# Recurrence of block one: products of two row halves into two banks, the dense steps between them taken out, visits merged

**Profiler page.** How to read it: one execution, slowest core, us unless ns; L and a number is a source line. 1 busy time by engine, 2 the same in 40 slices (tenths; PEclk the granted TensorE clock), 3 DMA queues, 4 the chain that set the end, 5 groups by cost and what they waited for, 6 DMA issues and landing times.

```text
span 3754.7 us, 51352 instructions
## 1 busy us (share of the span) xinstructions
PE 3466.1 (92%) x21663; PEld 2351.4 (63%) x21663; DVE 1478.9 (39%) x2488; ACT 571.3 (15%) x1091; POOL 488.0 (13%) x440
## 2 busy tenths in 40 slices
PE   8999999999999877777777769999999999999999
PEld 5877777775545322232322238744588888888888
DVE  5567777776313100000000024572133364554532
ACT  2122322222203000000000023201100010431000
POOL 2310110000000000000000000033000000455511
PEclk9999999999999999999999989999999999999999
DMA  4311111114043899999999986245333322223421
GB/s 121 90 48 54 54 54 53 51 52 149 24 168 149 358 421 422 422 422 421 420 420 420 419 287 160 76 111 119 89 112 112 113 68 90 79 90 124 151 104 72
DMA packets 322844, 672.81 MB, mean 179 GB/s; under 512 B 43276, under 2 KB 228022, under 8 KB 269781
## 3 DMA queue, kind: packets, MB, share of 16 engines
q1 hardware_dynamic: 313301, 635.31, 46.9%
q0 software_dynamic: 8768, 30.42, 2.2%
q10 hardware_dynamic: 576, 4.19, 0.3%
HBM read 639.58 MB, written 47.05 MB: 183 GB/s over the span
## 4 chain that ended last, share of the span: by engine, by line
PE 41%; SPq 23%; issue 1%; DMA 1%; DVE 1%; ACT 0%; POOLq 0%; POOL 0%; DVEq 0%; ACTq 0%
SPq L2211 23%; PE stream_bank L2800 20%; PE stream_bank L2705 7%; PE stream_bank L3466 5%; PE stream_bank L2703 2%; PE experts_run_bank L2257 1%; PE stream_bank L3266 1%; DMA whole_big<-in_expert_w_down 1%; PE stream_bank L3329 1%; PE stream_bank L3353 1%; PE experts_run_bank L2277 0%; PE stream_bank L2589 0%; PE stream_bank L3340 0%; ACT whole_big L2571 0%; DMA whole_big<-results 0%
## 5 line engine op out<-in xcount | busy, mean ns | idle before, releaser
L2800 PE MATMUL stream_bank<-whole_big 128*128 128x256 f32 x3584 | 782.8, 380 | 0.8 <-DVE whole_big L3937 0.6
L2800 PEld LDWEIGHTS stream_bank<-whole_big 128*128 128x128 f32 x3584 | 678.1, 190 | 97.6 <-issue 4.2
L2257 PE MATMUL experts_run_bank<-whole_big 128*64 128x512 f32 x2048 | 488.8, 624 | 171.0 <-DMA whole_big<-in_expert_w_gate 100.2
L332 PE MATMUL first_bank<-whole_big 128*128 128x256 f32 x2240 | 538.7, 390 | 0.0
L2257 PEld LDWEIGHTS experts_run_bank<-whole_big 128*64 128x64 f32 x2048 | 170.8, 143 | 487.5 <-issue 487.3
L332 PEld LDWEIGHTS first_bank<-whole_big 128*128 128x128 f32 x2240 | 414.7, 191 | 90.4 <-issue 30.1
L2851 DVE TENSOR_TENSOR whole_big<-stream_bank,whole_big 128x256 f32<-128x256 f32 x292 | 119.3, 421 | 424.0 <-PE stream_bank L2800 423.7
L2705 PE MATMUL stream_bank<-whole_big 128*128 128x512 f32 x640 | 278.8, 594 | 0.0
L2322 DVE TENSOR_TENSOR whole_big<-whole_big,experts_run_bank 128x512 f32<-128x512 f32 x16 | 11.0, 687 | 642.8 <-PE experts_run_bank L2257 642.8
L2277 PE MATMUL experts_run_bank<-whole_big 128*64 128x512 f32 x1024 | 230.0, 596 | 35.2 <-DMA whole_big<-in_expert_w_down 22.9
L2705 PEld LDWEIGHTS stream_bank<-whole_big 128*128 128x128 f32 x640 | 120.2, 190 | 145.5 <-issue 145.0
(11 more groups left out here) (483 smaller groups left out, 3669.6 us busy)
## 6 DMA issues: line engine op xcount, KB each, us to landing
whole_big<-in_expert_w_gate SPq DMA_DIRECT2D x128, 1024.0 KB, 27.8
whole_big<-in_expert_w_up SPq DMA_DIRECT2D x128, 1024.0 KB, 29.5
whole_big<-in_expert_w_down SPq DMA_DIRECT2D x128, 1024.0 KB, 26.6
whole_big<-in_w_in SPq DMA_DIRECT2D x110, 1024.0 KB, 5.8
whole_big<-in_w_out SPq DMA_DIRECT2D x16, 1024.0 KB, 7.4
whole_big<-in_w_out SPq DMA_DIRECT2D x8, 2048.0 KB, 12.8
gates_two<-whole_big SPq DMA_DIRECT2D x40, 256.0 KB, 8.1
whole_big<-gates_two POOLq DMA_DIRECT2D x40, 256.0 KB, 3.0
```

The costliest lines, as they stand in the source:

```text
L332: mm = pe.matmul(self.place(m), weights[:, k, :], left[:, k, :], start=(k == 0), stop=(k == 7))
L2257: mm = pe.matmul(bank[self.half(h), :], self.x_T[:, PARTS * q + k, self.half(h)], self.ring[slot][:, k, :], start=(q == 0 and k == 0), sto ...
L2800: mm = pe.matmul(self.place[m % 3], weights[:, k, :], left[:, k, :], start=(k == 0), stop=(k == self.k - 1))
```

**Timings so far.**

- time, median of 3: 3753.78 us (3753.25 to 3754.87)
- profiled execution, its span: 3754.7 us
- TensorE (PE) busy: 3466.1 us, 92%
- VectorE (DVE) busy: 1478.9 us, 39%
- ScalarE (ACT) busy: 571.3 us, 15%
- 64x64 score products, L836: 1280 instructions, 48.1 us, mean 221 ns
- chain that ended last: PE 41%, DMA queue of the expert weights 23%

**Computes.**

```python
def rwkv7_scan(r, decay, k, v, a, b):
    def step(S, inp):
        rt, wt, kt, vt, at, bt = inp
        sa = jnp.einsum('bhvk,bhk->bhv', S, at)
        S = S * wt[:, :, None, :] + sa[..., None] * bt[:, :, None, :] + vt[..., None] * kt[:, :, None, :]
        return S, jnp.einsum('bhvk,bhk->bhv', S, rt)
    _, y = lax.scan(step, S0, xs)          # 512 tokens, S is 64x64 for each of 16 heads
...
def first_block(...):
    proj = rms_norm(h, norm_mix) @ w_in
    y_conv = conformer_conv(conv_val, conv_gate, ...)
    y_rwkv = rwkv7_time_mix(rwkv_cols, ...)
    h = h + concatenate([y_conv, y_rwkv]) @ w_out
    h = h + hierarchical_moe(rms_norm(h, norm_ffn), ...)
```

**Change tried.** The PSUM banks become one tensor, and a "part" (half of a bank's columns) is addressed beside the bank. Products that read row half 0 and row half 1 into the same partitions now go to two banks, next to each other in the tensor, so that `settle` and its dense step are gone; those steps are done with the rest of their slot. The evictions read both banks in one instruction through a strided access pattern. The A0 visit has both score products and half of the k-a scores; the other half comes with the first level. MT, Q, most of Y and F are issued in one visit (M), the dense steps of M and F follow it. Y's last products are a visit by themselves. The products of chunk 0 in H and Q and those of chunks 0 and 7 in MT, which are not used, are left out.

```diff
@@ -685,19 +685,21 @@
-        bank = s.banks()
+        banks = s.ps("banks", [P, BANKS * T])
+        bank = [banks[:, i * T:(i + 1) * T] for i in range(BANKS)]
         dense.start(s, bank[0:2])
...
         dense.left, dense.left_sums = (u11, u12, u21, u22), (us1, us2, us4)
-        R = bank[2:8]
+        PLACES = (2, 5, 6, 3, 4, 7)
+        R = [bank[i] for i in PLACES]
         fold = W[:, 0:32]
...
                  "score", "turned", "tokens", "nt", "t_init", "levelled", "w_mm", "w_ev", "tm_mm", "tt_mm", "tm_ev", "tt_ev",
...
                  "f_mm", "state", "y_mm", "y_ev", "norm_mm", "centred", "y_sq", "var", "root", "pair_done",
@@ -721,6 +723,28 @@
+        def half_blk(x, part, c):
+            at = (part * 4 + c // 2) * C
+            return x[(c % 2) * C:(c % 2) * C + C, at:at + C]
+        def half_chan(x, part, c, h):
+            at = (part * 4 + c // 2) * C
+            return x[h * C:(h + 1) * C, at:at + C]
+        def two_halves(first, part):
+            at = PLACES[first]
+            return banks[:, at * T:(at + 2) * T].rearrange("p (b k t) -> p b k t", b=2, t=C)[:, :, 4 * part:4 * part + 4, :]
+        def by_heads(x):
+            return x.rearrange("p (h k t) -> p h k t", h=2, t=C)
+        def by_odd(x):
+            return x.rearrange("p (k b t) -> p b k t", b=2, t=C)
+        def wide_heads(mask):
+            return mask.unsqueeze(1).unsqueeze(1).broadcast_to([P, 2, NC // 2, C])
         def chunks(x):
@@ -831,9 +854,14 @@
-                def score(to, lhs, rhs, h):
+                def score(to, part, lhs, rhs):
+                    for c, h in by_chunk:
+                        mm = pe.matmul(half_blk(to[h], part, c), chan(lhs, c, h), chan(rhs, c, h), start=True, stop=True)
+                    mm.then_inc(sem["score"], 1)
+                def score_head(h):
                     for c in range(NC):
-                        mm = pe.matmul(blk(to, c, h), chan(lhs, c, h), chan(rhs, c, h), start=True, stop=True)
+                        mm = pe.matmul(half_blk(R[4], h, c), chan(k_c, c, h), chan(a_c, c, h), start=True, stop=True)
                     return mm
@@ -858,6 +886,7 @@
                         wait("t_init", 2 * j + 2)
+                        wait("tokens", 4 * j + 2)
                     if l < LEVELS - 1:
@@ -927,39 +956,32 @@
-                    def settle(mm, name):
-                        settled.did(mm)
-                        fill(name, 1)
-                        settled.wait()
                     r = r_c[j % 2]
...
                         wait("mt_ev", j)
+                        wait("q_ev", j)
                         wait("state", 7 * j)
-                    score(R[0], b_c, a_c, 0)
-                    settle(score(R[1], a_c, b_c, 0), "A0")
-                    score(R[0], b_c, a_c, 1).then_inc(sem["score"], 1)
-                    score(R[1], a_c, b_c, 1).then_inc(sem["score"], 1)
+                    score((R[0], R[3]), 0, b_c, a_c)
+                    score((R[0], R[3]), 1, a_c, b_c)
+                    if j:
+                        wait("g_ev", j)
+                    settled.did(score_head(0))
                     fill("A0")
...
                         wait("y_ev", j)
-                        wait("q_ev", j)
                     turn(R[2], a_c)
-                    turn(R[3], bh_c)
+                    turn(R[1], bh_c)
                     fill("A1")
-                    if j:
-                        wait("g_ev", j)
-                    settle(score(R[4], k_c, a_c, 0), "A2")
-                    score(R[4], k_c, a_c, 1).then_inc(sem["score"], 1)
                     if j:
...
                     level_w(j, 0)
+                    settled.wait()
+                    score_head(1).then_inc(sem["score"], 1)
                     fill("L0")
                     level_t(j, 0)
-                    wait("tokens", 4 * j + 2)
                     turn(R[3], kh_c)
@@ -970,12 +992,9 @@
                     level_t(j, 1)
-                    wait("tokens", 4 * j + 3)
-                    score(R[3], b_c, r, 0)
                     wait("tokens", 4 * j + 4)
-                    settle(score(R[4], k_c, r, 0), "L1b")
-                    score(R[3], b_c, r, 1).then_inc(sem["score"], 1)
-                    score(R[4], k_c, r, 1).then_inc(sem["score"], 1)
+                    score((R[3], R[4]), 0, b_c, r)
+                    score((R[3], R[4]), 1, k_c, r)
                     fill("L1b")
@@ -1006,7 +1025,7 @@
                     wait("tt_ev", 5 * j + 5)
-                    for c, h in by_head:
+                    for c, h in by_chunk[2:]:
                         mm = pe.matmul(tok(R[2], c, h), blk(Tt, c, h), tok(a_t, c, h), start=True, stop=True)
@@ -1018,46 +1037,34 @@
                     wait("h_ev", j + 1)
-                    for odd in range(2):
-                        for c, h in by_parity[odd]:
-                            mm = pe.matmul(chan(R[0], c, h), tok(H, c, h), tok(bh_t, c, h), start=True, stop=True)
-                        if odd:
-                            mm.then_inc(sem["mt_mm"], 1)
-                        for c, h in by_parity[odd]:
-                            mm = pe.matmul(chan(R[3], c, h), tok(H, c, h), blk(rbT, c, h), start=True, stop=True)
-                        if odd:
-                            mm.then_inc(sem["q_mm"], 1)
-                        else:
-                            settle(mm, "M")
+                    for c, h in by_chunk[2:-2]:
+                        pe.matmul(half_chan(R[3 * (c % 2)], 0, c, h), tok(H, c, h), tok(bh_t, c, h), start=True, stop=True)
+                    for c, h in by_chunk[2:]:
+                        mm = pe.matmul(half_chan(R[3 * (c % 2)], 1, c, h), tok(H, c, h), blk(rbT, c, h), start=True, stop=True)
+                    mm.then_inc(sem["q_mm"], 1)
+                    wait("g_ev", j + 1)
+                    for c, h in by_chunk:
+                        to = half_chan(R[1 + c % 2], 1, c, h)
+                        pe.matmul(to, tok(G, c, h), blk(rbT, c, h), start=(c < 2), stop=False, skip_group_check=True)
+                        mm = pe.matmul(to, tok(v_t, c, h), blk(rkT, c, h), start=False, stop=(c == 0), skip_group_check=True)
+                    for c, h in by_chunk[:-2]:
+                        to = half_chan(R[1 + c % 2], 0, c, h)
+                        pe.matmul(to, tok(kh_t, c, h), tok(v_t, c, h), start=False, stop=False, skip_group_check=True)
+                        mm = pe.matmul(to, tok(bh_t, c, h), tok(G, c, h), start=False, stop=(c == 0), skip_group_check=True)
+                    mm.then_inc(sem["f_mm"], 1)
                     fill("M")
-                    wait("g_ev", j + 1)
-                    for odd in range(2):
-                        for c, h in by_parity[odd]:
-                            if c < NC - 1:
-                                pe.matmul(chan(R[1], c, h), tok(kh_t, c, h), tok(v_t, c, h), start=(c == 0), stop=False, skip_group_check=True)
-                                mm = pe.matmul(chan(R[1], c, h), tok(bh_t, c, h), tok(G, c, h), start=False, stop=(c == 0), skip_group_check=True)
-                        if odd:
-                            mm.then_inc(sem["f_mm"], 1)
-                        else:
-                            settle(mm, "F")
                     fill("F")
...
                         for h in range(2):
-                            mm = pe.matmul(chan(R[1], c, h), chan(MT, c, h), chan(S, c, h), start=False, stop=True, skip_group_check=True)
+                            mm = pe.matmul(half_chan(R[1 + c % 2], 0, c, h), chan(MT, c, h), chan(S, c, h), start=False, stop=True, skip_group_check=True)
                         mm.then_inc(sem["f_mm"], 1)
...
                     wait("state", 7 * j + 7)
-                    for odd in range(2):
-                        for c, h in by_parity[odd]:
-                            to = chan(R[2], c, h)
-                            pe.matmul(to, tok(G, c, h), blk(rbT, c, h), start=(c == 0), stop=False, skip_group_check=True)
-                            mm = pe.matmul(to, tok(v_t, c, h), blk(rkT, c, h), start=False, stop=(c == 0), skip_group_check=True)
-                        settle(mm, "Y")
                     for c, h in by_chunk[2:]:
-                        mm = pe.matmul(chan(R[2], c, h), chan(S, c, h), chan(r, c, h), start=False, stop=True, skip_group_check=True)
+                        mm = pe.matmul(half_chan(R[1 + c % 2], 1, c, h), chan(S, c, h), chan(r, c, h), start=False, stop=True, skip_group_check=True)
                     mm.then_inc(sem["y_mm"], 1)
@@ -1200,7 +1207,7 @@
                     token(j, 0, a_t, R[2])
-                    token(j, 1, bh_t, R[3])
+                    token(j, 1, bh_t, R[1])
                     units("A1")
@@ -1241,14 +1248,14 @@
                     units("H")
-                    wait("mt_mm", j + 1)
-                    act.activation(MT, R[0][:, :], ACT.Copy).then_inc(sem["mt_ev"], 1)
+                    wait("q_mm", j + 1)
```

(31 more changed lines are left out.)

**Predicted.** TensorE was taken to set the pace where the change acts. Merged visits (24.5 us) and dropped products (3.8 us) gave 28 us, less 2 us for waits: 3728 us predicted, range 3706 to 3739.

**After the run.** Change in run time: -1.7%.

| | before | after |
|---|---|---|
| time, median | 3754.32 us (3753.25 to 3756.68) | 3692.74 us (3691.62 to 3692.77) |
| ratio, 95% interval | | 0.983 (0.9818 to 0.9843) |
| span of the profiled execution | 3754.7 us | 3691.0 us |

The account below looks back on a forecast made before the run.

Parts of the forecast that it names:

- TensorE sets the pace and the experts move forward by as much: In the recurrence, removed TensorE time shortens block one, and the experts behind it start earlier by as much.
- Nine visits a pair, 0.34 us each, 24.5 us: Per row pair, nine merged visits in scores, M, F and Y save 0.34 us each; over eight pairs 24.5 us.
- Eight products a pair fewer, 3.8 us: Eight products a pair go, two instructions each: 128 times 0.029 us, 3.8 us.
- I expect no large gain from mixing row halves, so the small instructions stay at 0.029 us: Small matmul instructions of the recurrence keep holding TensorE for 0.029 us each; no gain from mixing was counted.
- 2 us given back to tighter waits: The M visit needs G at once and VectorE's update of r waits for ScalarE's copy: 2 us lost.
- the 54 ns only to price a loss: Newly mixed products one after another, 54 ns instead of 29: some 150 a pair add 60 us, 3786 us; slower 0.06.

**Why the prediction had the direction right and the size wrong.**

The kernel went from 3754.3 to 3692.7 us, 61.6 us, where 26 were forecast. The gain has two parts of about the same size. One was forecast: nine visits a pair to the small products are merged away. The other was not, and it is the main cause of the outcome beyond the forecast: products of the two row halves now lie next to each other, which halves what a small matmul instruction holds TensorE for, from 0.029 to 0.015 us. With the order alone put back, so that each visit does one row half and then the other, the kernel took 3722.8 us: 30 us of the 61.6 (28 us, if each kernel is set against the kernel before as measured beside it).

- *TensorE sets the pace and the experts move forward by as much: right.* A pair of the recurrence went from 102.2 to 94.3 us, the experts' first work came 63.3 us earlier, the program ended 63.7 us earlier.
- *Nine visits a pair, 0.34 us each, 24.5 us: right in kind, a little low.* Dense steps put back at 72 places in the changed kernel cost 31.9 us, 0.44 us each. TensorE's own rows still show 0.14 us at a visit's start and 0.20 us at the return; an undisturbed pair grew by 3.6 us, to 97.9, of which nine times 0.34 is 3.1. Most of what is left of the 3.6 us stands in the short visits of M: 32 instructions of Y take 0.69 us there and 28 of F 0.68 us, where 0.015 us each and 0.14 us for the visit make 0.62 and 0.56. The rest of the 31.9 us was not taken apart. The Trainium skill, "TensorEngine Tiling (Array Packing)", section Key Properties, says that changing the tiling mode drains TensorE; the trace agrees, in that 12 dense instructions and 4 of them both take 0.20 us more than their own 0.215 us each.
- *Eight products a pair fewer, 3.8 us: not run alone.* With order and visits both put back, 6.1 us remain to the kernel before (3749.6 against 3755.7), which has room for it.
- *"I expect no large gain from mixing row halves, so the small instructions stay at 0.029 us": wrong, and this is the step that failed.* Some 300 instructions a pair went to 0.015 or 0.016 us: 300 times 0.0137 times 8 is 33 us. With the forecast's 24.5 and 3.8 it makes 61 us, against 61.6 measured, but so close a match is partly luck, because the two parts depend on each other: putting the visits back costs 31.9 us, and putting the order back as well 25.0 more.
- *2 us given back to tighter waits: of that size, but not by the waits that were named.* Neither the M visit's need of G nor the update of r waiting for ScalarE's copy shows as a wait of TensorE. The wait for the state went from 8.9 to 8.4 us, and a pause of 2.3 us in all appeared in the M visit of two pairs; what ends it the profile does not show.

Why the order matters follows from which quarters of the array neighbouring products use. A quarter is a row half (64 of the partitions that operands are read from) by a column half (64 of the partitions that the result is written to); the trace does not name it, and it is read from the operands' places in the code. In every order where neighbouring products use two quarters, an instruction costs 0.029 us: one row half with both column halves (scores before), or both on the diagonal (the products of the matrix inversion, which the change leaves alone). Where four are used it costs 0.015 to 0.016. The single starts show why: with two quarters in use, two instructions start within 0.01 us and the next two 0.058 us later; with four, four start within 0.02 us and the next four again 0.058 us later. So in these rows a quarter is held for 0.058 us by an instruction, and the quarters work side by side. Neighbours need not take turns one by one: in Y and F four instructions in a row use the same quarter, and in the long visit four still start at a time.

A dense instruction gives 64 columns in 54 ns (0.215 us for 256), so the old 0.029 us already was two products at a time; the prediction used the 54 ns only to price a loss, and took 0.029 us for a floor without asking what held it. The Trainium skill, "TensorEngine Tiling (Array Packing)", section Key Properties, also says that tiles can load weights and multiply independently of each other; the trace agrees, 0.029 us with two quarters and 0.015 us with four.

Rivals that fell: it is not the length of the visit, for 32 scores with mixed halves took 0.62 us in a short one. It is not two banks in turn: with the products of the matrix inversion issued alternately into two banks, these stayed at 0.029 us, and the kernel at 3696.5 us.

My first form of the theory was too strict as well. With one half after the other, but several changes of half within a visit, the kernel lost only 15 us (3707.7) and not 32, because at each change the first products of the new half run beside the last of the old, worth about 0.2 us (32 instructions in 0.90 us with one change, 1.08 us with none). A pair of that kernel has 13 such changes; 13 times 0.2 us off 4.1 us a pair leaves 12 us in all, near the 15 measured. With one change a visit the kernel lost 30 us, where this form gave 28. What sets the 0.058 us of a quarter, weight load or columns, was not tried.

**What to carry to other kernels.**

Before taking a small product's time between starts for a floor, compare it with the dense rate per column, look at how many start together, and count how many parts of the array its neighbours use; if it is half of the dense time for its columns, two run side by side and four might. Order small products so that neighbours fall into all four quarters, give the row halves different banks for that, as this change does (whether one bank would do was not tried), and do them in as few visits between dense work as the evictions allow: here the order was worth 25 to 30 us and the visits 27 to 32. What a visit costs, and that two small instructions start at a time, could both be read from the kernel before in the order of time.

**What the runs showed of the hardware that was not expected.**

- A 64x64 float32 product's matmul instruction holds TensorE for 0.029 us with two quarters in use and 0.015 us with four (64 instructions in 0.98 us, with their weight loads).
- Alternating the row half alone does nothing when the column half moves with it (0.117 us for four instructions).
- At a change of row half in a visit, about 0.2 us of products overlap (0.90 us for 32 instructions instead of 1.08).
- Small products need not start in the order of the program, to which the description of the kernel before holds TensorE: there, one instruction of a score (L836) starts just before the last three of the products that stand ahead of it (L866, the matrix inversion):

```profile
531.56 0.27 PE L836 MATMUL first_bank<-whole_big 64*64 64x64 f32 x1
531.56 0.28 PE L866 MATMUL first_bank<-whole_big 64*64 64x64 f32 x3
```
